# A hybrid decoder trunk: three stages begin in another order, and attention scores become split fp32r products

**Profiler page.** The page is one execution under the profiler, slowest core; times in us unless marked ns, Lnnn a source line. Parts: engine busy times, 40 slices in busy tenths (PEclk is TensorE's granted clock), DMA queues, the critical chain, the costliest instruction groups (busy, mean ns, idle before and its releaser), DMA issues. The chain is left out here.

```text
span 3635.6 us, 42884 instructions
## 1 busy us (share of the span) xinstructions
PE 3277.4 (90%) x15804; PEld 2506.6 (69%) x15805; DVE 1373.2 (38%) x1912; ACT 1084.0 (30%) x1717; POOL 624.0 (17%) x488
## 2 busy tenths in 40 slices
PE   5899999999599999988999999899799499999970
PEld 4677888888489999976777777777688344444430
DVE  6544386477334444432232222334222411111117
ACT  3455211111133333323434343336332011111113
POOL 3110111111322212201101010034322100001004
PEclk8999999999799999998999999999899599999995
DMA  2211211120222323223121211643232456896429
GB/s 111 90 57 66 70 59 68 65 81 35 86 86 80 96 84 81 83 76 147 62 79 64 79 61 39 210 150 123 104 118 104 170 196 235 316 347 241 167 116 375
DMA packets 164061, 443.15 MB, mean 122 GB/s; under 512 B 13361, under 2 KB 70721, under 8 KB 147937
## 3 DMA queue, kind: packets, MB, share of 16 engines
q1 hardware_dynamic: 137760, 345.90, 28.0%
q0 software_dynamic: 16928, 61.52, 4.5%
q10 hardware_dynamic: 9216, 33.56, 2.3%
HBM read 310.12 MB, written 130.81 MB: 121 GB/s over the span
## 5 line engine op out<-in xcount | busy, mean ns | idle before, releaser
L145 PE MATMUL front_pp<-h_hi,front_w_hi 128*128 128x512 f32 (+1 forms) x1152 | 455.7, 396 | 27.5 <-POOL h_lo L483 27.5
L146 PE MATMUL front_pp<-h_lo,front_w_hi 128*128 128x512 f32 (+1 forms) x1152 | 451.6, 392 | 0.0
L147 PE MATMUL front_pp<-h_hi,front_w_lo 128*128 128x512 f32 (+1 forms) x1152 | 451.4, 392 | 0.0
L2134 PE MATMUL moe_pu<-moe_wa,moe_xT 128*128 x832 | 368.3, 596 | 4.6 <-issue 2.9
L583 DVE SCALAR_TENSOR_TENSOR front_work<-front_work,front_taps 128x2048 f32<-128x2048 f32 x120 | 312.4, 2604 | 4.3
L2134 PEld LDWEIGHTS moe_pu<-moe_wa,moe_xT 128*128 128x128 f32 x832 | 158.8, 191 | 205.0 <-issue 205.0
L145 PEld LDWEIGHTS front_pp<-h_hi,front_w_hi 128*128 128x128 f32 (+1 forms) x1152 | 217.3, 189 | 77.4 <-POOL h_lo L483 20.2
L146 PEld LDWEIGHTS front_pp<-h_lo,front_w_hi 128*128 128x128 f32 (+1 forms) x1152 | 217.3, 189 | 48.1 <-issue 1.9
L147 PEld LDWEIGHTS front_pp<-h_hi,front_w_lo 128*128 128x128 f32 (+1 forms) x1152 | 217.2, 189 | 47.2
L487 POOL TENSOR_TENSOR front_w_lo<-front_raw,front_w_hi 128x1024 fp32r<-128x1024 f32 x37 | 110.7, 2993 | 701.4 <-ACT front_w_hi L379 701.4
L2153 PE MATMUL moe_py<-moe_wb,moe_prodT 128*128 x416 | 194.8, 611 | 37.5 <-issue 24.7
(11 more groups left out here) (341 smaller groups left out, 6106.3 us busy)
## 6 DMA issues: line engine op xcount, KB each, us to landing
moe_wa<-in_w_dram SPq DMA_DIRECT2D x32, 2048.0 KB, 11.0
moe_wb<-in_w_dram SPq DMA_DIRECT2D x32, 1024.0 KB, 6.9
y_blocks<-moe_y ACTq DMA_DIRECT2D x52, 512.0 KB, 6.0
mix_gate<-wide SPq DMA_DIRECT2D x48, 512.0 KB, 3.9
wide<-front_work SPq DMA_DIRECT2D x20, 1024.0 KB, 6.4
front_raw<-in_w_blocks_dram SPq DMA_DIRECT2D x37, 512.0 KB, 4.3
kept<-front_work SPq DMA_DIRECT2D x12, 1024.0 KB, 6.4
delta_qkv<-kept SPq DMA_DIRECT2D x48, 256.0 KB, 11.6
```

What stands on the lines that cost most here:

```text
L145: eng.matmul(out, w_hi(k), x_hi(k), start=(k == 0), stop=False)
L146: eng.matmul(out, w_hi(k), x_lo(k), start=False, stop=False)
L147: last = eng.matmul(out, w_lo(k), x_hi(k), start=False, stop=(k == n - 1))
L2134: last = pe.matmul(pu[:, p, :], xT[:, p, k * P:(k + 1) * P], wa[:, bass.ds(slot, 1), k, :].rearrange("p a n -> p (a n)"), start=(k == 0), ...
```

**Timings so far.**

| what | value |
|---|---|
| median of 3 runs | 3637.35 us |
| lowest, highest | 3635.1, 3637.62 us |
| profiled execution, its own time | 3637.21 us |
| its span in the trace | 3635.6 us |
| mean granted TensorE clock | 0.955 |
| TensorE (PE) busy | 3277.4 us, 90% |
| VectorE (DVE) busy | 1373.2 us, 38% |
| ScalarE (ACT) busy | 1084.0 us, 30% |
| GpSimd (POOL) busy | 624.0 us, 17% |

**Computes.**

```python
def forgetting_attention(q, k, v, log_f):
    c = jnp.cumsum(log_f.astype(f32), axis=1)
    ...
    def block(args):
        qi, ci, start = args
        s = jnp.einsum("bhqd,bhkd->bhqk", qi, kt) * scale + (ci[..., :, None] - ck[:, :, None, :])
        qpos = start + jnp.arange(Q_BLOCK)
        s = jnp.where(kpos[None, :] <= qpos[:, None], s, -jnp.inf)
        return jnp.einsum("bhqk,bhkd->bhqd", jax.nn.softmax(s, axis=-1), vt)
    ...
```

**Patch.** In delta, the second gate weight block is loaded ahead of the second chunk, ScalarE computes the first decay before it splits that block, and GpSimd sets up Y and the first level's masks before the first low part. In attention, the scores, formerly one fp32 matmul of two instructions each, are three fp32r products of split q and k; the mask is an fp32r product too; q and k are split by groups of 512 tokens, high on ScalarE and low on VectorE, each input has a semaphore of its own, and the first gate weights are split after v and the first two groups. In the out stage, the first tile's high part is made before the weights are split, and the first product takes the weights slice by slice.

```diff
@@ delta, sync
             load(0)
             stream.load(sp, 0)
+            stream.load(sp, 1)
             sp.dma_start(dn[:, :], dn_norm).then_inc(dn_in, 16)
             load(1)
-            stream.load(sp, 1)
@@ delta, scalar
             stream.high(act, 0)
+            decay(0)
             stream.high(act, 1)
-            decay(0)
@@ delta, gpsimd
+            start_y(0)
+            make_level(pool, st, c, 0)
             stream.low(pool, 0)
-            make_level(pool, st, c, 0)
-            start_y(0)
             masks(0)
             stream.low(pool, 1)
@@ attention, tiles
-        qT, kT, v = ph.sb("qT", [P, T]), ph.sb("kT", [P, T]), ph.sb("v", [P, T])
+        v = ph.sb("v", [P, T])
+
+        q_hi, q_lo, k_hi, k_lo = (ph.sb(n, [P, T], F32R) for n in ("q_hi", "q_lo", "k_hi", "k_lo"))
+        ident_r, negtri_r = ph.sb("ident_r", [P, P], F32R), ph.sb("negtri_r", [P, P], F32R)
@@ attention, sync
                 if h:
-                    sp.wait_ge(e["emptied"], h * 6)
+                    sp.wait_ge(e["emptied"], h * NG)
+                    sp.wait_ge(e["qk_low"], h * 2 * NG)
                 for n, s in enumerate((S_V, S_Q, S_K)):
-                    sp.dma_start(staged[:, n, :], wide[h * STEP + s]).then_inc(staged_in, 16)
+                    sp.dma_start(staged[:, n, :], wide[h * STEP + s]).then_inc(staged_in[n], 16)
...
             stage(0)
+            stream.load(sp, 0)
             lose(0)
-            for f in range(3):
-                stream.load(sp, f)
+            stream.load(sp, 1)
+            stream.load(sp, 2)
@@ attention, tensor
                 def score(i):
+                    if i % GT == 0:
+                        pe.wait_ge(e["qk_low"], (h * NG + i // GT + 1) * 2)
...
-                        last = pe.matmul(big[:, m % 2, 0:n], qT[:, i * P:(i + 1) * P], kT[:, s * G:s * G + n], start=True, stop=not diag)
+                        tile, keys = slice(i * P, (i + 1) * P), slice(s * G, s * G + n)
+                        pe.matmul(big[:, m % 2, 0:n], q_hi[:, tile], k_hi[:, keys], start=True, stop=False)
+                        pe.matmul(big[:, m % 2, 0:n], q_hi[:, tile], k_lo[:, keys], start=False, stop=False)
+                        last = pe.matmul(big[:, m % 2, 0:n], q_lo[:, tile], k_hi[:, keys], start=False, stop=not diag)
                         if diag:
-                            last = pe.matmul(big[:, m % 2, n - P:n], c.ident[:, :], c.negtri[:, :], start=False, stop=True)
+                            last = pe.matmul(big[:, m % 2, n - P:n], ident_r[:, :], negtri_r[:, :], start=False, stop=True)
@@ attention, scalar
-            stream.high(act, 0)
-            stream.high(act, 1)
+            act.activation(ident_r[:, :], c.ident[:, :], ACT.Copy).then_inc(e["rounded"], 1)
+            act.activation(negtri_r[:, :], c.negtri[:, :], ACT.Copy).then_inc(e["rounded"], 1)
...
-                for n, dst in ((1, qT), (2, kT)):
-                    act.activation(dst[:, :], staged[:, n, :], ACT.Copy).then_inc(e["emptied"], 1)
+                for g in range(NG):
+                    tok = slice(g * G, (g + 1) * G)
+                    for n, dst in ((1, q_hi), (2, k_hi)):
+                        if g == 0:
+                            act.wait_ge(staged_in[n], h * 16 + 16)
+                        act.activation(dst[:, tok], staged[:, n, tok], ACT.Copy).then_inc(e["qk_high"], 1)
+                    if h == 0 and g < 2:
+                        stream.high(act, g)
@@ attention, vector
+                for g in range(NG):
+                    tok = slice(g * G, (g + 1) * G)
+                    for n, (high, low) in enumerate(((q_hi, q_lo), (k_hi, k_lo))):
+                        dve.wait_ge(e["qk_high"], (h * NG + g) * 2 + n + 1)
+                        dve.tensor_tensor(low[:, tok], staged[:, n + 1, tok], high[:, tok].bitcast(F32), ALU.subtract).then_inc(e["qk_low"], 1)
                 dve.wait_ge(lost_in, h * 16 + 16)
                 bias(0)
@@ out stage, tensor
             pe.sem_inc(e["product"], 2)
-            pe.wait_ge(e["wo_lo"], KD)
-            pe.wait_ge(const_in, 48)
...
-                last = split_products(pe, px[:, p, cols], lambda k: m_hi[:, p, k, :], lambda k: m_lo[:, p, k, :],
+                def part(k):
+                    if isinstance(t, int) and t == 0 and half == 0:
+                        pe.wait_ge(e["wo_lo"], k + 1)
+                    return m_hi[:, p, k, :]
+
+                last = split_products(pe, px[:, p, cols], part, lambda k: m_lo[:, p, k, :],
...
                 for half in range(2):
                     product(0, 0, half)
+                pe.wait_ge(const_in, 48)
@@ out stage, scalar
+            high_part(0, 0)
             for k in range(KD):
                 if k >= 4:
                     act.wait_ge(w_in[k % 4], 16)
                 act.activation(wo_hi[:, k, :], staged[k], ACT.Copy).then_inc(e["wo_hi"], 1)
-            high_part(0, 0)
             high_part(1, 1)
```

More of the change, by code:

```diff
@@ L1445, in forgetting_attention @@
         po, pot = ph.ps("po", [P, G]), ph.ps("pot", [P, G])
-        staged_in, lost_in, h_in, o_out = ph.sem("staged_in"), ph.sem("lost_in"), ph.sem("h_in"), ph.sems("o_out", 2)
+        staged_in, lost_in, h_in, o_out = ph.sems("staged_in", 3), ph.sem("lost_in"), ph.sem("h_in"), ph.sems("o_out", 2)
         names = ("filled", "scored", "turned", "t_pv", "o_turned",
-                 "emptied", "exped", "t_copied", "biased", "nm_ready", "on_ready", "o_stored", "v_chain")
+                 "emptied", "exped", "t_copied", "biased", "nm_ready", "on_ready", "o_stored", "v_chain", "rounded", "qk_high", "qk_low")
         e = {n: ph.sem(n) for n in names}
@@ L1546, in turn_out @@
                     pe.transpose(pot[:, 0:P], on[:, i % 2, :], c.ident[:, :]).then_inc(e["o_turned"], 1)
-                pe.wait_ge(staged_in, h * 48 + 48)
+                pe.wait_ge(staged_in[0], h * 16 + 16)
                 if h:
@@ L1553, in _ @@
                     if g >= 2:
-                        pe.wait_ge(e["emptied"], h * 6 + g - 1)
+                        pe.wait_ge(e["emptied"], h * NG + g - 1)
                     for t in range(GT * g, GT * (g + 1)):
@@ L1559, in _ @@
                     stream.products(pe, 16)
-                pe.wait_ge(e["emptied"], h * 6 + 6)
+                pe.wait_ge(e["emptied"], h * NG + NG)
+                if h == 0:
+                    pe.wait_ge(e["rounded"], 2)
                 score(0)
@@ L1586, in _ @@
                 base = h * ALL
-                act.wait_ge(staged_in, h * 48 + 48)
                 if h:
```

**Forecast.** TensorE was taken to bound attention, idling about 2 us per head. Products 20, delta 8, attention's start 5, low parts -2 and out stage 7 sum to 38 us, so 3599, given as 3600 us, between 3586 and 3615.

**Outcome.** Faster: a run takes 1.2% less time than it did.

The changed kernel takes 3594.09 us (median; 3592.12 to 3594.54), against 3637.48 us before: 43.4 us less, a ratio of 0.9881 with a 95% interval of 0.9866 to 0.9896. The forecast was 3600 us, between 3586 and 3615.

A forecast was written before the change was run, and what follows sets the result against it.

The forecast's parts named there:

- fp32r products save 28 us, and the two score banks take 8 of them; net 20 us: Attention heads: scores and mask, 131 us as fp32, cost 28 us less as fp32r; bank waits lose 8 us; net 20.
- The bank term: Attention: with two score banks VectorE paces third and fourth groups, losing 0.4 to 0.5 us a row, 8 us in all.
- Narrow fp32r products might run at fp32's rate: Attention: under 512 columns fp32r might take 1.68 ns a column, costing 41 us more; time about 3643 us; slower given 0.03.
- The forecast's 3643 us for the slower kernel: Whole kernel: time if fp32r groups of 384, 256 and 128 columns cost 41 us more and the mask nothing less.
- Delta starts 8 us earlier: Delta: decay first and level 0 masks built earlier move all up by about 8 us; TensorE idled 11.6 us for first nAT.
- Attention's start wins 5 us: Attention's start: ScalarE stood before gate weights ahead of v, first score at 1650.77; the new order gives about 5 us.
- The low parts cost each later head 0.7 us, 2 us in all: Attention: low parts of all keys, done before the first bias, cost later heads about 0.7 us each, 2 us.
- The out stage wins 7 us: Out stage: weight splits and first tile's low part come early, the first product follows the weight splits; 7 us won.

**Why the prediction was right in its time, and where its steps were not.**

The kernel got faster by 43.4 us, 3637.48 to 3594.09 us; the forecast was 37 us less, 3600 us. The largest single cause is that attention scores and their mask as fp32r products take TensorE less time than as fp32: with fp32 products put back and all else kept, the body of attention (from the first transposes of probabilities to the last output transpose) was 609.6 us in place of 588.8 us, and the kernel 18.7 us slower. The starts of delta and of the out stage, put back together, cost another 18.7 us, about 10 and 9. The start of attention won 6.3 us ahead of its first transposes of probabilities, and some 2.7 us of that were lost again behind them, where TensorE's granted clock was still 0.5 for 5.8 us.

**fp32r products save 28 us, and the two score banks take 8 of them; net 20 us.** The net was right: 20.8 us. The free saving was right too: with three PSUM banks for the scores in place of two, so that TensorE hardly waits for VectorE to empty one, fp32r was 27.0 us faster than fp32. It was read from steps between starts, 1.68 and 0.45 ns a column, and not from the durations of single matmuls. The Trainium skill, FP8 and Floating Point Precision, section TensorE Precision Notes, says that true fp32 is four passes through the array; the trace agrees, with 0.86 us for 512 fp32 columns beside 0.23 us for one fp32r product, and three of the latter are what the change issues.

**The bank term was explained wrongly.** The forecast put 0.4 to 0.5 us lost on a row (the scores of one query tile) of three or four groups and 8 us on all of them. There are 32 such rows, so its own figure makes 13 to 16 us, and the third bank gave back 16.0 us. What it left out is that the fp32 products already waited for VectorE: a third bank won 9.8 us with them. The extra loss by the change is 6.2 us, near the 8 us, but the step as written does not lead there: two errors cancelled, and that the net of 20 us was hit is in part luck.

**Narrow fp32r products might run at fp32's rate.** This was the forecast's way to a slower kernel, and in the kernel before all fp32r products of this stage were 512 columns wide, which could not exclude it. The trace after does; the lines are from the start of the last head:

```profile
2084.35 0.28 PE L1526 MATMUL fox_big<-fox_k_lo,fox_q_hi 128*128 128x128 f32 x1
...
2084.46 0.27 PE L1527 MATMUL fox_big<-fox_k_hi,fox_q_lo 128*128 128x128 f32 x1
...
2085.77 0.28 PE L1526 MATMUL fox_big<-fox_k_lo,fox_q_hi 128*128 128x256 f32 x1
...
2085.89 0.28 PE L1527 MATMUL fox_big<-fox_k_hi,fox_q_lo 128*128 128x256 f32 x1
...
2090.27 0.34 PE L1526 MATMUL fox_big<-fox_k_lo,fox_q_hi 128*128 128x384 f32 x1
...
2090.45 0.33 PE L1527 MATMUL fox_big<-fox_k_hi,fox_q_lo 128*128 128x384 f32 x1
```

The step is 0.11 us at 128 columns, 0.12 at 256 and 0.18 at 384; at 0.45 ns a column they would be 0.06, 0.12 and 0.17. Only the narrowest pays, with the 0.11 us floor that the forecast had put on it. The Trainium skill, TensorE: Matmul & The Clock Gate, section LDWEIGHTS (loading the stationary operand), gives a weight load of 128 columns as 128 / 1.2, 107 ns. At a granted clock of 1.0 (2.4 GHz) the trace agrees with that floor. At 0.5 (1.2 GHz) it does not: at the start of the first head (starts at 1628.20, 1628.42 and 1628.63 us) products of the same size stepped by 0.22 and 0.21 us. The forecast's 3643 us for the slower kernel would by its own terms be 3642 us without the bank loss and 3650 us with it.

**Delta starts 8 us earlier.** It was 10.1 us between the first matmul and the last transposes, and with that start put back the stretch was 667.4 us again, against 657.4 us. The reason held: ScalarE makes the decay before it splits the second weight block, and the transposes of nAT, the first products that need the decay, came 9.0 us earlier after the first matmul. About 1 us more was won behind them, and the clock would account for it: before, TensorE's granted clock stayed at 0.5 for 5.7 us of work behind its long wait; after the change, for 3.4 us; half of the difference, some 1.2 us, is an estimate of what that saved.

**Attention's start wins 5 us because ScalarE no longer stands before the gate weights ahead of v.** The size was near, the reason was at best a part of it. From the end of delta to the first transposes of probabilities 6.3 us were won (32.7 to 26.4 us). With v, q and k waited for together again, all other changes kept, 3.9 of them were gone and the kernel took 3598.9 us. The other 2.4 us stayed; how ScalarE's order and the splits by groups share them stays open. The step overlooked that v has a semaphore of its own now, so TensorE's first wait for a load fell from 14.3 to 9.4 us. ScalarE's new order did bring the first score, but not the first probabilities, much nearer: they wait for VectorE, which makes eight low parts before the first bias, two of them at 2.4 us beside GpSimd; with GpSimd held back, so that none took over 0.7 us, the first exponential came 1.8 us sooner after the first transposes of v. And the forecast put nothing down for the clock, which took back part of what was won; the next point has it.

**The low parts cost each later head 0.7 us, 2 us in all.** Not seen. In each of the three later heads the first transposes of probabilities came 9.6 us after the first of v in both kernels (in the last, 2109.26 to 2118.88 and 2078.27 to 2087.85). About the same 2.5 us were lost for another reason. The kernel with fp32 products and the low parts still made had a body 2.5 us longer than the kernel before, all of it in the first head. The table gives, from the traces, how long TensorE's granted clock was 0.5 behind the first head's first transposes of probabilities, and by how much that head took longer from there to the next head than the second head did (us).

| kernel | at 0.5 | longer |
|---|---|---|
| before | 0.1 | -0.3 |
| changed, starts of delta and out stage put back | 3.2 | 1.9 |
| changed | 5.8 | 2.7 |
| changed, fp32 products | 5.9 | 2.8 |
| changed, three banks | 6.0 | 2.8 |

The loss grows with the time at the lower level and is about half of it (0.45 to 0.6), as one expects where each product takes 0.43 us in place of 0.23 us. In the kernel before TensorE worked without a wait that the profile lists from its first score (1650.77), 5.3 us before those transposes, and the clock was up by then; in the changed kernel it worked from 1631.27, then waited 2.83 us for the first probabilities, and the clock rose only 5.8 us behind that. That the wait is what kept it down is argued from these traces and not shown by a run of its own.

**The out stage wins 7 us.** The first product came 9.6 us earlier after the mix stage. Inside the first tile some of it was given back: products now follow VectorE's weight slices and step by 1.13 to 1.14 us a slice (starts at 2553.17, 2554.31, 2555.44 and 2556.58) where the three products of a slice cost 0.69 us, and the tile's first transposes came 21.0 us after its first product in place of 19.2 us. Up to the experts 6.3 us of the 9.6 us were left against the kernel before and 8.7 us against the kernel with that start put back. These two have the same out stage and differ by 2.4 us; an estimate of 1.5 us of that is the clock, at 0.5 for the first 3.0 us of the stage's products in the kernel before and for the first 5.9 us in the other, and the rest stays open.

In sum the terms were 20 + 8 + 5 - 2 + 7 = 38 us, and the measured ones 20.8 for the products, 10 for delta, 6.3 for attention's start, 6 to 9 for the out stage, and 2.5 lost in the body. Delta was clearly above its term; attention's start was above it too, but 3.6 us once the 2.7 us at the lower clock are counted against it. The loss of 2 us was booked at the right size for a cause that did not occur. The time was 6 us under 3600.

**What to carry to other kernels.**

Cost matmuls by the step from start to start in a stretch where TensorE never waits, for each form and width, and count the rows that a loss falls on before you write the total. When a producer gets faster than its consumer, look at how many banks stand between them: here two banks held back 9.8 us with the slow products and 16.0 us with the fast ones, and a third bank, made by putting two small outputs into one, brought the kernel to 3577.04 us. At the head of a phase, list every semaphore that its first instruction counts: one that three loads share makes the first wait for the last. And when you start a phase earlier, look at the granted clock behind its start: here 2.7 of the 6.3 us won went back in that way.

**What the runs showed of the hardware that was not expected.**

A two-tensor subtraction of VectorE over 128x512 takes 0.69 us alone and 2.43 to 2.46 us while GpSimd runs its own of 128x1024 (2.35 us); with GpSimd held back all eight took 0.68 or 0.69 us. It is as if VectorE stood still until GpSimd was through. Short instructions do it too: in delta a copy of 128x4 took 2.07 us (957.29 to 959.36) beside GpSimd's subtraction (956.98 to 959.33), and a copy of the same size right behind it 0.16 us. The Trainium skill, GPSIMD Engine Reference, section Specifications, says that GpSimd shares its SBUF interfaces with VectorE and contends with instructions that have two SBUF inputs; for the subtractions these runs agree.

The wait view can miss a wait. In the kernel before, no wait of a matmul for VectorE's maxima was listed, only 37.2 us against the weight loads; a third bank won 9.8 us there. In the changed kernel the matmuls were listed with 7.1 us, and a third bank won 16.0 us, since the first step behind each wait was 0.33 us in place of 0.23 us and the idle time counts from modelled ends.
